# Deciding duplicate expert rows once, from 16 groups of claims, in a decoder block with product-key experts

## The edit

The claims of a unit are now summed in 4 groups of 4 picks, each group in 128 columns of its own. ScalarE makes the named claims from a bf16 one-hot, VectorE drops the sums of more than one claim (`CLASH`) and keeps the highest name over the groups and units, so there is one table entry for an expert, split into two bf16 parts. A pick whose table entry is a higher name gives its v row up to that owner. All 64 picks of a partition are looked up and decided before the first v row is fetched; `first_out` and `turn_first` are done for all units at once. The coefficients are laid out by one-hots of the owner's partition (`hot_p`) and place (`mask_k`), in two phases of two units, as three bf16 parts (`posts`), and matmuls write `spread` by way of PSUM and ScalarE. The queries of all four units are made on TensorE ahead of the first claim. The order of tiles has 46 u tiles first (48 before), then 18 pairs of a v and a u tile (16 before). The ring, its size and the weight loads stay as they were.

```diff
-HALVES = 2
-LOOKS = TOPK // 2
+CLASH = CLAIM + PICKS
+GROUPS = 4
+PER = TOPK // GROUPS
+PICKED = UNITS * TOPK
+PHASES = ((0, 2), (2, 4))
+SPAN = 2 * TOPK
+LOTS = 4
...
-    seq = u[0] + u[1] + u[2]
-    for k in range(TOPK):
-        seq += [u[3][k], v[0][k]]
-    return seq + v[1] + v[2] + v[3]
+    all_u, all_v = sum(u, []), sum(v, [])
+    seq = all_u[:ALONE]
+    for i in range(PICKED - ALONE):
+        seq += [all_v[i], all_u[ALONE + i]]
+    return seq + all_v[PICKED - ALONE:]
...
-                    c = NKEY * (unit // 2)
-                    m = pe.matmul(sc[:, 0, c:c + NKEY], hot_a[:, k, :], claims[:, k, :], start=unit % 2 == 0 and k == 0,
-                                  stop=unit % 2 == 1 and k == TOPK - 1)
+                    c = NKEY * (k // PER)
+                    m = pe.matmul(sc[:, unit % 2, c:c + NKEY], hot_a[unit % 2][:, k, :], claims[:, k, :], start=k % PER == 0,
+                                  stop=k % PER == PER - 1)
                 m.then_inc(claimed, 1)
 
             def turn_first(unit):
 
...
+                pe.wait_ge(rq_t_ready, UNITS)
+                for group in range(GROUPS):
+                    n = GROUPS * unit + group
+                    if n >= 2:
                         pe.wait_ge(first_t_ready, n - 1)
-                    for q in range(4):
-                        m = pe.transpose(tr[:, group % 2, P * q:P * q + P], hot_a[:, 4 * group + q, :], ident)
+                    for q in range(PER):
+                        m = pe.transpose(tr[:, group % 2, P * q:P * q + P], hot_a[unit % 2][:, PER * group + q, :], ident)
                     m.then_inc(first_turned, 1)
 
-            def look_up(unit, lo, hi):
-
+            def look_up(n):
+
+                if n < 2:
+                    pe.wait_ge(rq_read, UNITS)
+                else:
+                    pe.wait_ge(look_read, n - 1)
                 pe.wait_ge(table_ready, 1)
...
+                pe.wait_ge(first_t_ready, n + 1)
+                for q in range(PER):
+                    for part in range(2):
+                        m = pe.matmul(z[:, n % 2, NKEY * q:NKEY * q + NKEY], hot_at[:, n // GROUPS, PER * (n % GROUPS) + q, :],
+                                      table[:, part, :], start=part == 0, stop=part == 1)
+                m.then_inc(looked, 1)
...
+            def post(phase, lot):
+
+                n = LOTS * phase + lot
+                span = TOPK * (PHASES[phase][1] - PHASES[phase][0])
+                pe.wait_ge(posts_ready, phase + 1)
+                pe.wait_ge(hot_p_ready, lot + 1)
+                if n < 2:
+                    pe.wait_ge(look_read, UNITS * GROUPS)
                 else:
-                    pe.wait_ge(gates_ready, unit)
-                for k in range(TOPK):
-                    m = pe.matmul(yps[:, 0:UNITS * TOPK], hot_a[:, k, :], posts[:, k, :], start=k == 0, stop=k == TOPK - 1)
+                    pe.wait_ge(spread_ready, n - 1)
+                for i in range(LOT):
+                    for part in range(3):
+                        m = pe.matmul(z[:, n % 2, span * i:span * i + span], hot_p[lot][:, :, i],
+                                      posts[part][:, 0:span, LOT * lot + i], start=part == 0, stop=part == 2)
                 m.then_inc(posted, 1)
...
+            for unit in range(UNITS):
+                claim_experts(unit)
+                turn_first(unit)
+            for n in range(UNITS * GROUPS):
+                look_up(n)
+            turn_owners()
+            pe.wait_ge(sums_out, UNITS)
+            for b in range(2):
+                pe.matmul(sc[:, b, :], alpha_i[:, :], x1[:, b, :], start=True, stop=False)
+            turn_coefs(0)
+            for lot in range(LOTS):
+                post(0, lot)
...
+            beside = {(1, 0): lambda: turn_coefs(1),
+                      (2, 4): lambda: spread_norm(V_LN2G), (2, 8): lambda: spread_norm(V_LN2B)}
+            for lot in range(LOTS):
+                beside[1, 4 + 2 * lot] = lambda lot=lot: post(1, lot)
...
+            def name_claims(unit):
+
+                act.wait_ge(second_ready, unit + 1)
+                if unit:
+                    act.wait_ge(claimed, unit)
+                for k in range(TOPK):
+                    c = K_SLOT + TOPK * unit + k
+                    m = act.activation(claims[:, k, :], hot_b[unit][:, k, :], ACT.Copy, scale=con[:, c:c + 1])
+                m.then_inc(claims_ready, 1)
+
+            def claims_out(unit):
+
+                act.wait_ge(claimed, unit + 1)
+                if unit >= 2:
+                    act.wait_ge(merged, unit - 1)
+                act.activation(claim_sums[unit % 2][:, :], sc[:, unit % 2, :], ACT.Copy).then_inc(sums_out, 1)
+
             def first_out(unit):
 
...
+                claims_out(unit)
+                for group in range(GROUPS):
+                    act.wait_ge(first_turned, GROUPS * unit + group + 1)
+                    act.activation(hot_at[:, unit, PER * group:PER * group + PER, :].rearrange("p k s -> p (k s)"),
+                                   tr[:, group % 2, :], ACT.Copy).then_inc(first_t_ready, 1)
+
+            def sum_up(n):
+
+                act.wait_ge(look_cut, n + 1)
+                for q in range(PER):
+                    k, c = PER * n + q, NKEY * q
+                    m = act.activation(z[:, n % 2, c:c + NKEY], z[:, n % 2, c:c + NKEY], ACT.Copy, accum_out=found[:, k:k + 1])
+                m.then_inc(look_read, 1)
...
             def claim(unit):
 
+                if unit >= 2:
+                    dve.wait_ge(first_turned, GROUPS * (unit - 1))
+                one_hot(hot_a[unit % 2], unit, 0).then_inc(first_ready, 1)
+                one_hot(hot_b[unit], unit, 1).then_inc(second_ready, 1)
+
+            def merge(unit):
+
+                dve.wait_ge(sums_out, unit + 1)
+                bank = claim_sums[unit % 2][:, :]
+                dst = bank if unit else best_sums[:, :]
+                m = dve.scalar_tensor_tensor(out=dst, in0=bank, scalar=CLASH - 0.5, in1=bank, op0=ALU.is_lt, op1=ALU.mult)
                 if unit:
...
+                    link(m)
+                    m = dve.tensor_tensor(best_sums[:, :], best_sums[:, :], bank, ALU.max)
+                m.then_inc(merged, 1)
+                dve.wait_ge(merged, unit + 1)
+
+            def make_table():
+
+                link(dve.tensor_reduce(top[:, :], best_sums[:].rearrange("p (g b) -> p b g", g=GROUPS), AX, ALU.max))
+                link(dve.tensor_copy(table[:, 0, :], top[:, :]))
+                dve.tensor_tensor(table[:, 1, :], top[:, :], table[:, 0, :], ALU.subtract).then_inc(table_ready, 1)
+                link(dve.memset(coef[:, :, :], 0.0))
...
+            def decide():
+
+                all_names = con[:, K_SLOT:K_SLOT + PICKED]
+                dve.wait_ge(look_read, UNITS * GROUPS)
+                dve.tensor_tensor(owner[:, :], found[:, :], all_names, ALU.max).then_inc(owner_ready, 1)
+                dve.tensor_tensor(guest[:, :], found[:, :], all_names, ALU.is_gt)
+                link(dve.scalar_tensor_tensor(out=eid[:, :].rearrange("p (u k) -> p u k", u=UNITS), in0=half_id[:, :, 0, :],
+                                              scalar=float(NKEY), in1=half_id[:, :, 1, :], op0=ALU.mult, op1=ALU.add))
+                dve.scalar_tensor_tensor(out=expert_v[:, :], in0=guest[:, :], scalar=float(ABSENT), in1=eid[:, :],
                                          op0=ALU.mult, op1=ALU.add).then_inc(expert_v_ready, 1)
...
+            def hot_owners(lot):
+
+                dve.wait_ge(counts_ready, 1)
+                dve.tensor_tensor(hot_p[lot][:, :, :], count_rows[:, :, :],
+                                  owner_p[:, LOT * lot:LOT * lot + LOT].unsqueeze(1).to_broadcast([P, P, LOT]), ALU.is_equal)\
+                    .then_inc(hot_p_ready, 1)
+
+            def mask_owners(phase):
+
+                lo, hi = (TOPK * unit for unit in PHASES[phase])
+                if phase:
+                    dve.wait_ge(posts_ready, phase)
+                link(dve.tensor_tensor(mask_k[:, 0:hi - lo, :].rearrange("p k (j i) -> p k j i", i=LOT),
+                                       count_rows[:, lo:hi, :].unsqueeze(2).to_broadcast([P, hi - lo, LOTS, LOT]),
+                                       owner_k[:, :].rearrange("p (j i) -> p j i", i=LOT).unsqueeze(1)
+                                       .to_broadcast([P, hi - lo, LOTS, LOT]), ALU.is_equal))
...
+            def make_posts(phase):
+
+                span = TOPK * (PHASES[phase][1] - PHASES[phase][0])
+                dve.wait_ge(coef_turned, phase + 1)
+                turned_coef = misc[:, T * phase:T * phase + T]
+                link(dve.tensor_copy(coef_parts[:, 0, :], turned_coef))
+                link(dve.tensor_tensor(coef_rest[:, :], turned_coef, coef_parts[:, 0, :], ALU.subtract))
+                link(dve.tensor_copy(coef_parts[:, 1, :], coef_rest[:, :]))
```

(222 more changed lines are left out.)

249 lines of the change are left out of this document (58 added, 191 removed).

## What the kernel has to compute

```python
D_MODEL, SEQ, DEPTH = 2048, 512, 1
N_HEADS, N_KV_HEADS, HEAD_DIM, WINDOW = 32, 4, 64, 128
PEER_HEADS, N_KEYS, D_KEY, TOPK = 8, 128, 256, 16
...
def _mixer(x, cos, sin, w_in, b_in, ...):
    z = x @ w_in + b_in                       # 7,680 columns -> glu_in, q, k, v, gate_a, gate_b
    ...
    m = jax.nn.sigmoid(gate_a) * y_conv + jax.nn.sigmoid(gate_b) * y_attn
    return m @ w_mix_out

def _peer_chunk(xc, w_peer_q, sub_keys_1, sub_keys_2, expert_u, expert_v):
    C = xc.shape[0]
    q = (xc @ w_peer_q).reshape(C, PEER_HEADS, 2, HALF_KEY)
    s1 = jnp.einsum('chd,nd->chn', q[:, :, 0], sub_keys_1, preferred_element_type=jnp.float32)
    s2 = jnp.einsum('chd,nd->chn', q[:, :, 1], sub_keys_2, preferred_element_type=jnp.float32)
    v1, i1 = lax.top_k(s1, TOPK)
    v2, i2 = lax.top_k(s2, TOPK)
    cand = (v1[..., :, None] + v2[..., None, :]).reshape(C, PEER_HEADS, TOPK * TOPK)
    cidx = (i1[..., :, None] * N_KEYS + i2[..., None, :]).reshape(C, PEER_HEADS, TOPK * TOPK)
    best, pos = lax.top_k(cand, TOPK)
    eidx = jnp.take_along_axis(cidx, pos, axis=-1).reshape(C, PEER_HEADS * TOPK)
    g = jax.nn.softmax(best, axis=-1).reshape(C, PEER_HEADS * TOPK)
    u = expert_u[eidx]
    h = jnp.einsum('cd,ced->ce', xc, u, preferred_element_type=jnp.float32)
    a = (jax.nn.gelu(h, approximate=False) * g).astype(xc.dtype)
    return jnp.einsum('ce,ced->cd', a, expert_v[eidx])

def reference(x, ...):
    x = _layer_norm(ALPHA * x + _mixer(x, ...), ln1_g[0], ln1_b[0])
    return _layer_norm(ALPHA * x + _peer(x, ...), ln2_g[0], ln2_b[0])
```

## The kernel as it stood

| what | before |
|---|---|
| time, median of 3 runs | 734.31 us (732.37 to 735.66) |
| the profiled execution's own time; its span on the slowest core | 731.46 us; 729.6 us |
| TensorE matmul, VectorE, ScalarE, GpSimd busy | 508.0, 376.3, 84.8, 206.8 us |
| moved by DMA | 238.60 MB, mean 327 GB/s |
| VectorE's u products | 64 of 2,289 ns |
| TensorE's v matmuls | 512, 126.2 us busy |

### Its profile

One profiled execution on the slowest core, in us unless ns is written; L12 is line 12 of the kernel. 1 busy time (PEld: TensorE's weight loads), 2 busy tenths in 40 slices (PEclk: granted clock), 3 DMA queues, 4 the chain that ended last, 5 costly groups with the idle time before them and its releaser, 6 DMA issues.

```text
span 729.6 us, 6461 instructions; the slowest of 8 cores (724.9 to 729.6 us)
## 1 busy us (share of the span) xinstructions
PE 508.0 (70%) x2508; PEld 219.1 (30%) x2508; DVE 376.3 (52%) x752; ACT 84.8 (12%) x267; POOL 206.8 (28%) x135
## 2 busy tenths in 40 slices
PE   3799999998676776687933036322395788999974
PEld 0112332343222222155613034121241334444321
DVE  0500299321100100119999999999995946573002
ACT  0000010643000010021010013300131010100000
POOL 0000000000000000004383547856787743244500
PEclk9899999999999999878975555555599799989998
DMA  9999999999999999999999999999999999979994
GB/s 266 320 336 337 340 340 341 335 340 340 338 342 336 340 342 335 342 340 336 334 336 334 336 338 337 334 336 336 336 327 337 339 334 340 321 268 291 334 339 146
DMA packets 27444, 238.60 MB, mean 327 GB/s; under 512 B 4667, under 2 KB 4923, under 8 KB 5471
## 3 DMA queue, kind: packets, MB, share of 16 engines
q0 software_dynamic: 18432, 122.10, 49.6%
q1 hardware_dynamic: 8982, 116.09, 47.3%
HBM read 249.78 MB, written 0.52 MB: 343 GB/s over the span
## 4 chain that ended last, share of the span: by engine, by line
DMA 39%; DVE 31%; PE 22%; issue 4%; POOL 3%; ACT 0%; DVEq 0%; SPq 0%; POOLq 0%
DMA ring<-weights 28%; DVE ring L1341 12%; DMA ring<-exp_v,expert_v 8%; PE sc L761 7%; PE z L422 5%; DMA ring<-exp_u,expert 3%; DVE prod L1054 2%; DVE uc L1055 2%; PE z L705 2%; POOL ring L392 2%; DVE hot_a L1220 2%; DVE claims L1226 2%; POOL ring L388 1%; PE yps L717 1%; PE z L472 1%
## 5 line engine op out<-in xcount | busy, mean ns | idle before, releaser
L388 POOL DMA_INDIRECT ring<-exp_u,expert x64 | 118.1, 1845 | 285.0 <-DVE expert L1209 210.2
L1341 DVE SCALAR_TENSOR_TENSOR ring<-ring,x 128x2048 f32<-128x2048 f32 x64 | 144.0, 2289 | 12.0 <-DMA ring<-exp_u,expert 8.5
L761 PE MATMUL sc<-ring,spread 128*64 128x512 f32 x512 | 126.2, 637 | 24.3 <-DMA ring<-exp_v,expert_v 24.3
L392 POOL DMA_INDIRECT ring<-exp_v,expert_v x64 | 87.2, 1362 | 74.6 <-PE sc L761 50.0
L422 PE MATMUL z<-ring,xT 128*64 128x512 f32 x384 | 92.3, 618 | 18.0 <-DMA ring<-weights 18.0
L761 PEld LDWEIGHTS sc<-ring,spread 128*64 128x64 f32 x512 | 35.5, 144 | 101.1 <-issue 63.5
L676 PE MATMUL sc<-claims,hot_a 128*128 128x128 f32 x128 | 22.7, 360 | 51.1 <-DVE claims L1226 51.1
L422 PEld LDWEIGHTS z<-ring,xT 128*64 128x64 f32 x384 | 26.3, 140 | 69.7 <-issue 43.2
L705 PE MATMUL z<-table,hot_at 128*128 128x256 f32 x128 | 39.7, 452 | 8.4 <-ACT z L912 8.4
L422 PE MATMUL z<-ring,mT 128*64 128x512 f32 x128 | 34.3, 686 | 15.7 <-DMA ring<-weights 15.1
L676 PEld LDWEIGHTS sc<-claims,hot_a 128*128 128x128 f32 x128 | 22.0, 272 | 52.1 <-issue 52.1
(11 more groups left out here) (256 smaller groups left out, 554.6 us busy)
## 6 DMA issues: line engine op xcount, KB each, us to landing
ring<-weights SPq DMA_DIRECT2D x54, 2048.0 KB, 38.1
xT<-x_t SPq DMA_DIRECT2D x1, 1152.0 KB, 14.3
ring<-exp_u,expert POOLq DMA_INDIRECT x64, 23.3
ring<-exp_v,expert_v POOLq DMA_INDIRECT x64, 19.5
out<-y SPq DMA_DIRECT2D x2, 256.0 KB, 2.4
xT<-x_t SPq DMA_DIRECT2D x1, 384.0 KB, 3.9
par<-params SPq DMA_DIRECT2D x1, 272.0 KB, 20.2
con<-consts SPq DMA_DIRECT2D x1, 172.0 KB
```

The costliest lines, as they stand in the source:

```text
L388: pool.indirect_dma_start(ring[n % RING][:, :], None, exp_u, bass.IndirectOffsetOnAxis(ap=expert[:, unit, k:k + 1], axis=0)).then_inc(gath ...
L392: pool.indirect_dma_start(ring[n % RING][:, :], None, exp_v, bass.IndirectOffsetOnAxis(ap=expert_v[:, unit, k:k + 1], axis=0), bounds_chec ...
L761: m = pe.matmul(sc[T * e:T * e + T, b, :], spread[:, unit, k, :], w[:, c:c + B], start=False, stop=last)
L1341: dve.scalar_tensor_tensor(out=row, in0=row, scalar=1.0, in1=x2[:].rearrange("p c f -> p (c f)"), op0=ALU.mult, op1=ALU.mult, accum_out=hi ...
```

## Timing with the edit

Run time went down by 1.1%.

The changed kernel takes 725.30 us (median of 10 runs, 722.58 to 727.48) where the kernel before takes 732.46 us beside it (10 runs, 731.47 to 735.66): a ratio of 0.9894, 95% interval 0.9874 to 0.9914, 7.2 us less. The profiled execution took 729.39 us with a span of 727.5 us, longer than any of those ten runs, so its span isn't to be set against the 729.6 us of before; its stretches and durations are.

A forecast was written before the change was run, and what follows sets the result against it. The prediction took the kernel to be bound by DMA, gathers at about 338 GB/s, where the change acts. It summed 734.3 - 6 - 5 + 3 = 726 us, less 2 us: 724 us, range 715 to 736.

The forecast's parts named there:

- Late dips closed: From 620 to 680 us, look-ups moved ahead of the v tiles should win back about 6 us.
- Rows saved: In the gathers, 100 to 300 more rows skipped, 0.8 to 2.5 MB, worth about 5 us.
- The ring's lead: Near 480 to 510 us the lead shrinks to one or two tiles, costing 3 us of lost DMA time.
- The 2 us taken off: The ring may well keep its lead, so the sum of 726 us was lowered by 2 us.
- The rival: Before the 35th u product, eight bf16 operations of 2.29 us starve the ring; about 742 us; chance of slower 0.12.

## Afterwards

### Why the prediction held, and which of its terms were off

The measured time, 725.3 us against 732.5 us before, is close to the 724 us that were forecast, and inside 715 to 736 us. The saving was smaller than forecast: 7.2 us, where 724 us was reckoned from a kernel before of 734.3 us, so as 10.3 us. The bound was named rightly: the cores' DMA moves 335 to 340 GB/s in most stretches of both kernels, and the time follows the bytes and the stretches in which the rate falls. The Trainium skill's HBM Reference (Specifications, TRN2) gives about 358 GB/s as the share of each core when both cores of a pair stream; the trace's 340 GB/s from 100 to 300 us in both kernels lies 5% below that.

The main cause of the gain is the v rows that are no longer fetched: the gathers fall from 121.94 to 118.98 MB a core, 361 rows of 8 KB. With 3.23 MB of rows fetched again in the changed kernel (122.21 MB), it took 725.8 us against 717.3 us on the same chip, as long as the kernel before, 726.2 us. The new order of work is the condition for the whole gain, and no gain by itself: with as many bytes as before it took 1.0005 and, on another chip, 1.0027 (1.0005 to 1.0050) of the time of the kernel before, and the kernel before with 2.99 MB of rows left out took 721.4 us, so the old order passed on 4.8 us of 8.9.

Which rows they are can be counted from the reference's inputs and the two kernels' rules (mean of a core; the bytes come out as 121.93 and 118.96 MB):

| picks of one expert | experts | rows not fetched, before | rows not fetched, after |
|---|---|---|---|
| 2 | 1,261 | 1,261 | 1,169 |
| 3 | 287 | 203 | 516 |
| 4 and more | 61 | 37 | 177 |

So experts with three or more picks bring the gain, and some pairs within one group of claims are lost. The kernel before already skipped one row for most experts with three picks.

Term by term:

- Late dips closed, forecast at 6 us, the largest term: this step failed. The 7.7 us that it rests on were read from 620 to 680 us on the slowest core of one execution, with 261 and 305 GB/s from 640 to 680 us. Over the eight cores the rate there was 319 GB/s, which is 40 x 17 / 336 = 2 us. With the matmuls that pay the coefficients (posts) cut to 1 in 16 in the kernel before no dip was left, for 0.7 us (ratio 0.9984, 0.9959 to 1.0010). What TensorE's relief is worth shows only with fewer bytes: with 2.99 MB left out, the old order's dip deepened to 291 GB/s, TensorE being full there, and the new order took 4.1 us less. That those two kernels lack different rows, the old order's later in time, may have a part in it; no run separates this.
- Rows saved, forecast as 100 to 300 rows and about 5 us: the mechanism, groups of three or more against lost pairs, was right and its size too small. It was 361 rows. Fetching 394 rows again cost 8.5 us in the new order, so 361 are 7.8 us by that measure. The estimate had no count of how many picks share an expert.
- The ring's lead (the slots filled ahead of VectorE), forecast to shrink near 480 to 510 us and to cost 3 us: right in place, and about right in size. DMA fell to 311, 314 and 325 GB/s from 480 to 520 us in the mean on three chips, which is 3.0, 2.6 and 1.3 us. With 6.1 us less VectorE work there the kernel took 716.8 us in place of 720.1 us. A second dip, 327 GB/s from 400 to 440 us, wasn't forecast at that place; it cost 1 us, and on the two other chips there was none (337 and 339 GB/s).
- The 2 us taken off because the ring might keep its lead: no run bears them out, as the lead was short on all three chips.
- The rival, eight bf16 operations of 2.29 us each that starve the ring and end at 742 us: they took 1.22 us. The row that the rival rested on had an f32 input; with bf16 on both sides 2048 columns take 1,220 ns. The Trainium skill's VectorE: DVE Perf Modes (The perf-mode tier table) gives 2,293 ns for a `tensor_tensor` of 2048 f32 elements and 1,224 ns for one of bf16; the trace agrees with 2,284 ns with an f32 input and 1,220 to 1,223 ns with bf16 alone.

That the sum came near is in part luck: the first two terms missed in opposite ways. On the fourth chip the order as a whole, its lost lead included, was worth 0.4 us and the rows 8.5 us, against 6 - 3 + 2 and 5 forecast.

What stays open is how much of the difference between chips is real: the changed kernel's ratio was 0.9894, 0.9941 and 0.9893 on three chips. How the few us that the new order wins late and loses early divide was measured only in part.

### What to carry to other kernels

In a kernel that DMA bounds, count bytes first, from the data if they depend on it: here rows no longer fetched paid 8.5 of the 9.6 us that their bytes take at 336 GB/s where the consuming engine could keep up, and 4.8 of 8.9 us in the order where it was full. Two halves of a change can be worth little apart and more together, so each is tried with and without the other, on one chip. A dip on the slowest core of one execution can be the worst of eight: here 283 GB/s against a mean of 319, and the mean was the better guide to what closing it is worth. A ring's lead is spent by stretches of other work that follow each other with too few products between them, so products should stand between such stretches, and ahead of each wait for another engine's answer.

### What was not expected of the hardware

- The kernel before took 732.5, 724.9, 724.1 and 726.2 us on four chips, the first over 1% above the others, as much as the change is worth. From 100 to 300 us DMA moved 339 GB/s in the mean of the eight cores on the first chip and 342 to 344 GB/s on the others.
- A gather of 128 rows with an out-of-bounds index for some of them saves most of the time of their bytes: 8.5 us for 3.23 MB, where 336 GB/s makes 9.6 us.
- The lighter VectorE queue after 480 us was worth 3.3 us by the medians of four and seven runs, where the DMA rates account for 2.4 us; the runs don't show that the two differ.
